# One token factor for two norms, and an attention's closing norm moved into the next projection

**Trace summary.** One profiled execution on the slowest core, in us unless ns is written; L12 is line 12 of the kernel. 1 busy time (PEld: TensorE's weight loads), 2 busy tenths in 40 slices (PEclk: granted clock), 3 DMA queues, 4 the chain that ended last, 5 costly groups with the idle time before them and its releaser, 6 DMA issues. The chain is left out here.

```text
span 4197.9 us, 69275 instructions
## 1 busy us (share of the span) xinstructions
PE 3823.1 (91%) x29032; PEld 3159.0 (75%) x29032; DVE 2178.1 (52%) x3642; ACT 1415.2 (34%) x2570; POOL 37.6 (1%) x49
## 2 busy tenths in 40 slices
PE   8999999999999899988888788899999989579998
PEld 6767777777767777767677677688888888468887
DVE  5675644444866544443556555443343365565444
ACT  3334532222335422232433444232122333453233
POOL 0000000000000000001000000000000000000000
PEclk9999999999999999999999999899999999689999
DMA  5342444433333444421011000212111220012222
GB/s 168 96 101 60 149 144 147 170 121 95 98 83 103 133 160 161 147 75 35 1 51 62 4 4 5 81 61 70 61 61 61 61 63 19 1 37 85 91 90 80
DMA packets 313959, 345.86 MB, mean 82 GB/s; under 512 B 23840, under 2 KB 289728, under 8 KB 307136
## 3 DMA queue, kind: packets, MB, share of 16 engines
q1 hardware_dynamic: 313664, 341.61, 25.6%
HBM read 318.77 MB, written 22.81 MB: 81 GB/s over the span
## 5 line engine op out<-in xcount | busy, mean ns | idle before, releaser
L290 DVE TENSOR_TENSOR weights_lo<-weight_ring,weights_hi 128x1024 fp32r<-128x1024 f32 x371 | 454.5, 1225 | 1298.4 <-ACT weights_hi L286 1298.2
L286 ACT ACTIVATE weights_hi<-weight_ring 128x1024 fp32r<-128x1024 f32 x371 | 392.7, 1059 | 1347.5 <-PE banks L337 1260.4
L337 PE MATMUL banks<-mlp_hidden_hi,weights_hi 128*128 128x512 f32 (+1 forms) x1280 | 478.6, 374 | 3.0 <-DVE mlp_hidden_lo L2415 3.0
L337 PE MATMUL banks<-mlp_hidden_lo,weights_hi 128*128 128x512 f32 (+1 forms) x1280 | 476.8, 372 | 0.0
L337 PE MATMUL banks<-mlp_hidden_hi,weights_lo 128*128 128x512 f32 (+1 forms) x1280 | 476.1, 372 | 0.0
L337 PE MATMUL banks<-normed_hi,weights_hi 128*128 128x258 f32 (+2 forms) x1328 | 444.6, 335 | 18.8 <-DVE diff_project_lo L643 9.3
L337 PE MATMUL banks<-mlp_lo,weights_hi 128*128 128x258 f32 (+2 forms) x1024 | 319.3, 312 | 0.0
L337 PE MATMUL banks<-normed_hi,weights_lo 128*128 128x258 f32 (+1 forms) x928 | 315.4, 340 | 2.7 <-issue 2.7
L337 PEld LDWEIGHTS banks<-normed_hi,weights_hi 128*128 128x128 f32 x1328 | 254.9, 192 | 48.6 <-issue 22.0
L337 PEld LDWEIGHTS banks<-mlp_hidden_hi,weights_hi 128*128 128x128 f32 x1280 | 240.5, 188 | 59.8 <-DVE mlp_hidden_lo L2415 7.6
L337 PEld LDWEIGHTS banks<-mlp_hidden_hi,weights_lo 128*128 128x128 f32 x1280 | 240.3, 188 | 46.6
(11 more groups left out here) (601 smaller groups left out, 7839.0 us busy)
## 6 DMA issues: line engine op xcount, KB each, us to landing
weight_ring<-in_w SPq DMA_DIRECT2D x64, 1024.0 KB, 5.3
mod_chunks<-in_mod_w SPq DMA_DIRECT2D x24, 2048.0 KB, 10.4
weight_ring<-in_w_in SPq DMA_DIRECT2D x42, 1024.0 KB, 5.4
weight_ring<-in_w_up SPq DMA_DIRECT2D x32, 1024.0 KB, 5.8
weight_ring<-in_w_down SPq DMA_DIRECT2D x32, 1024.0 KB, 5.0
weight_ring<-in_w_in SPq DMA_DIRECT2D x52, 512.0 KB, 4.2
weight_ring<-in_w_out SPq DMA_DIRECT2D x16, 1024.0 KB, 5.4
gate_logits_dram<-gates_staged SPq DMA_DIRECT2D x48, 256.0 KB, 4.5
```

The source lines that it names most:

```text
L286: act.activation(self.w_hi[:, t % 2], self._raw(t), ACT.Copy).then_inc(self.w_rounded, 1)
L290: dve.tensor_tensor(self.w_lo[:, t % 2], self._raw(t), self.w_hi[:, t % 2].bitcast(F32), ALU.subtract)\
L337: mm = pe.matmul(bank, a[:, k, :], b[:, k, t0:t0 + w], start=(k == 0 and n == 0), stop=(k == KD - 1 and n == 2))
```

**Timings so far.**

| what | value |
|---|---|
| median of 3 runs | 4202.71 us |
| the profiled execution, its own time and its span | 4199.96 us, 4197.9 us |
| TensorE (PE) busy | 3823.1 us, 91% |
| VectorE (DVE) busy | 2178.1 us, 52% |
| ScalarE (ACT) busy | 1415.2 us, 34% |
| first norm, 1843.40 to 1860.10: TensorE busy, clock | 3.95 of 16.70 us, 0.64 |
| attention's projection opening, 1860.10 to 1871.50 | 7.72 of 11.40 us, 0.62 |
| the same projection, 1898.00 to 1974.00 | 73.75 of 76.00 us, 1.00 |
| attention's end and closing norm, 2110.00 to 2140.00 | 17.75 of 30.00 us, 0.86 |
| transposes and the recurrent projection's opening, 2140.00 to 2155.00 | 9.38 of 15.00 us, 0.71 |
| the recurrent projection, 2155.00 to 2180.00 | 25.00 of 25.00 us, 1.00 |

**Computes.**

```python
def rms_norm(x, g):                      # EPS = 1e-6
    return x * lax.rsqrt(jnp.mean(x * x, axis=-1, keepdims=True) + EPS) * g

def first_block(...):
    for l in range(2):
        ...                              # three branches, merged into x
        h = rms_norm(x, g_mlp[l])
        x = x + jnp.square(jax.nn.relu(h @ w_up[l])) @ w_down[l]
    return rms_norm(x, g_final)          # "first norm"

def _ada(x, g, shift, scale):
    return rmsnorm(x, g) * (1.0 + scale) + shift

def second_block(x, c, ctx, ...):        # layer 0
    p_lat = _ada(x, norm1, sh1_l, sc1_l) @ w_in      # the first mixer's norm
    p_ctx = _ada(ctx, norm1, sh1_c, sc1_c) @ w_in
    # w_in columns 0..1535: diff attention, 1536..3327: recurrent (rwkv) branch
    #   diff attention closes with: o = rmsnorm(o, subln, eps=1e-5) * (1 - lam_init), per head
    #   recurrent branch opens with: f + (0.5 * (prev + nxt) - f) * mu     (token shift)
    x = x + g1_l * (concat(attention, recurrent) @ w_out)   # x is the normed x
    ...
```

**Modification.** The latent tokens are no longer multiplied by the first norm before the attention's projection. The last feed-forward of the first block also gathers two square sums per latent token, of x and of x times the final gain, and one per context token. From them the projection forms one factor for both norms, and uses the product of both gains. The multiplication of x itself moves into tiles 6 to 9 of the recurrent projection. The attention's squares, per-head sums, root, scaling and transposes, and the memsets, also move into the recurrent projection, as work beside its tiles. That projection rotates over three pairs of PSUM banks in place of four; bank 6 takes the transposes and bank 7 the widened factor. The fetch of its first weights is issued before the attention, whose probabilities now lie in the buffer of the mixer's output.

```diff
+class FinalSums:
+    def context_tile(self, dve, k):              # in up tiles 0..7 of the last quarter
+        ...
+        dve.tensor_tensor(self.spare[k % 2], x, x, ALU.mult).then_inc(self.bent, 1)
+        ...
+        dve.tensor_tensor(self.context, self.context, self.spare[k % 2], ALU.add).then_inc(self.totalled, 1)
+
+    def act(self, act, j, added, count):         # after the residual add of chunk j
+        act.wait_ge(added, count)
+        ...
+        act.activation(plain, x, ACT.Square)
+        act.activation(scaled, x, ACT.Square, scale=self.g_final(j)).then_inc(self.squared, 1)
+
+    def dve(self, dve, j):
+        ...
+            dve.tensor_tensor(self.plain, self.plain, plain, ALU.add)
+            dve.tensor_tensor(self.scaled, self.scaled, scaled, ALU.add).then_inc(self.gathered, 1)

+class TwiceNormed(Affine):
+    def columns(self, pe):                       # 2 + 4 + 4 sums over partitions
+        ...
+    def mean(self, dve):                         # five small steps in place of one
+        ...

 def affine_gemm(...,
-                settle=None, beside=None):
+                settle=None, beside=None, room=4, first=None):
 ...
-        return [ps[:, t % 4 * 2 + s, 0:w] ...]
+        return [ps[:, t % room * 2 + s, 0:w] ...]
 ...
-                    if t >= 4:
-                        pe.wait_ge(emptied, t - 3)
+                    if t >= room:
+                        pe.wait_ge(emptied, t - room + 1)
 ...
+                if first:
+                    first(dve)                   # the gains and the joint gain
                 rest(0)

-        # in diff_attention: the closing norm's block, then
-        to_channels(kit, "diff_y", y_tok, blocks, y, gain=..., early=following)
+class DiffEnd:
+    def scalar_first(self, act):
+        for b in range(self.BLOCKS):
+            act.activation(self.squares[:, b, :], self.y_tok[:, b, :], ACT.Square).then_inc(self.squared, 1)
+        ...
+    def vector_first(self, dve):                 # three memsets, six per-head sums, the mean
+        ...
+    def scalar(self, act, tile):
+        if tile == 0:
+            act.wait_ge(self.normed, 1)
+            act.activation(self.stats, self.stats, ACT.Sqrt).then_inc(self.rooted, 1)
+        if 5 <= tile < 11:
+            for b in range(tile - 5, tile - 4):
+                act.wait_ge(self.turned, b + 1)
+                act.activation(self.y[:, 0:4, b * P:(b + 1) * P],
+                               self.kit.ps[:, 6, :].rearrange("p (c n) -> p c n", c=4), ACT.Copy,
+                               scale=self.gain).then_inc(self.taken, 1)
+    def vector(self, dve, tile):
+        ...                                      # tile 1: reciprocal; tiles 2 to 4: scaling of two blocks each
+        if 6 <= tile < 10:
+            dve.wait_ge(self.widened, 1)
+            for k in range(2 * tile - 12, 2 * tile - 10):
+                x = self.x_lat[:, k, :]
+                dve.scalar_tensor_tensor(out=x, in0=x, scalar=self.g_final(k), in1=self.kit.ps[:, 7, :],
+                                         op0=ALU.mult, op1=ALU.mult)
+    def tensor(self, pe, tile):
+        ...                                      # tile 0: four matmuls widen the factor
+        if 5 <= tile < 11:
+            for b in range(tile - 5, tile - 4):
+                pe.wait_ge(self.scaled, b + 1)
+                if b >= 1:
+                    pe.wait_ge(self.taken, b)
+                for c in range(4):
+                    mm = pe.transpose(self.kit.ps[:, 6, c * P:(c + 1) * P], self.y_tok[:, b, c * P:(c + 1) * P],
+                                      self.kit.const("ident"))
+                mm.then_inc(self.turned, 1)

 # in second_block
-        norm(kit, "first_norm", x_lat, KD, SEQ, ...)
 ...
                     affine_gemm(kit, "rw_project", ...,
-                                low=True, settle=shift_tokens)
+                                low=True, settle=shift_tokens, beside=ending, room=3)
```

More of the change, by code:

```diff
@@ L400, in keep, with __init__, begin @@
         dve.wait_ge(self.placed, 1)
+class FinalSums:
+    def __init__(self, kit, x2, g_final, at):
+        self.kit, self.x2, self.g_final = kit, x2, g_final
+        self.plain, self.scaled, self.context = at[:, 0:SEQ], at[:, SEQ:2 * SEQ], at[:, 2 * SEQ:2 * SEQ + CTX]
+        self.spare = [at[:, 2 * SEQ + (n + 1) * CTX:2 * SEQ + (n + 2) * CTX] for n in range(2)]
+    def begin(self, slots):
+        self.slots = slots
+        self.squared, self.gathered, self.bent, self.totalled = (
+            self.kit.ph.sem(f"final_{s}") for s in ("squared", "gathered", "context_squared", "context_totalled"))
+    def context_tile(self, dve, k):
+        x = self.x2[:, k, 0:CTX]
+        if k == 0:
+            dve.tensor_tensor(self.context, x, x, ALU.mult).then_inc(self.totalled, 1)
+            return
+        if k >= 3:
+            dve.wait_ge(self.totalled, k - 1)
+        dve.tensor_tensor(self.spare[k % 2], x, x, ALU.mult).then_inc(self.bent, 1)
+        dve.wait_ge(self.bent, k)
+        dve.wait_ge(self.totalled, k)
+        dve.tensor_tensor(self.context, self.context, self.spare[k % 2], ALU.add).then_inc(self.totalled, 1)
+    def act(self, act, j, added, count):
+        act.wait_ge(added, count)
+        if j >= 3:
+            act.wait_ge(self.gathered, j - 2)
+        plain, scaled = (self.plain, self.scaled) if j == 0 else self.slots[j % 2]
+        x = self.x2[:, j, CTX:]
+        act.activation(plain, x, ACT.Square)
+        act.activation(scaled, x, ACT.Square, scale=self.g_final(j)).then_inc(self.squared, 1)
+    def dve(self, dve, j):
+        if j >= 1:
+            dve.wait_ge(self.squared, j + 1)
+            if j >= 2:
+                dve.wait_ge(self.gathered, j - 1)
+            plain, scaled = self.slots[j % 2]
+            dve.tensor_tensor(self.plain, self.plain, plain, ALU.add)
+            dve.tensor_tensor(self.scaled, self.scaled, scaled, ALU.add).then_inc(self.gathered, 1)
 class SquareSum:
@@ L706, in scale, with __init__, high_shift, low @@
         return ins
+class TwiceNormed(Affine):
+    def __init__(self, kit, name, x, gain, shift, hi, lo, row, slots, sums, made):
+        super().__init__(kit, name, x, T2, gain, shift, hi, lo, row, slots)
+        self.sums, self.made = sums, made
+        self.late = SEQ // P
+        self.kept = kit.stat[:, self.blocks:self.blocks + self.late]
+    def high_shift(self, act):
+        super().high_shift(act)
+        act.wait_ge(*self.made)
+    def low(self, dve, ks, given=False):
+        if 0 in ks:
+            dve.wait_ge(*self.made)
+        super().low(dve, ks, given)
+    def columns(self, pe):
+        early = self.blocks - self.late
+        ones = self.kit.const("ones")[:, 0:1]
+        sources = [(self.sums.context, early, 0), (self.sums.plain, self.late, early),
+                   (self.sums.scaled, self.late, self.blocks)]
+        for total, blocks, at in sources:
+            for b in range(blocks):
+                mm = pe.matmul(self.kit.ps[:, 7, at + b:at + b + 1], total[:, b * P:(b + 1) * P], ones, start=True, stop=True)
+        mm.then_inc(self.summed, 1)
+    def mean(self, dve):
+        early, n = self.blocks - self.late, self.blocks
+        bank = self.kit.ps[:, 7, :]
+        dve.wait_ge(self.summed, 1)
+        dve.tensor_scalar(self.stat[:, 0:early], bank[:, 0:early], 1.0 / D_MODEL, EPS, ALU.mult, ALU.add)
+        dve.tensor_scalar(self.kept, bank[:, early:n], 1.0 / D_MODEL, EPS, ALU.mult, ALU.add).then_inc(self.stepped, 1)
+        dve.wait_ge(self.stepped, 1)
+        dve.tensor_scalar(self.stat[:, early:n], self.kept, EPS * D_MODEL, None, ALU.mult).then_inc(self.stepped, 1)
+        dve.wait_ge(self.stepped, 2)
+        dve.tensor_tensor(self.stat[:, early:n], self.stat[:, early:n], bank[:, n:n + self.late], ALU.add)\
+            .then_inc(self.stepped, 1)
+        dve.wait_ge(self.stepped, 3)
+        dve.tensor_scalar(self.stat[:, early:n], self.stat[:, early:n], 1.0 / D_MODEL, None, ALU.mult)\
+            .then_inc(self.stepped, 1)
+    def root(self, act):
+        every = self.kit.stat[:, 0:self.blocks + self.late]
+        act.wait_ge(self.stepped, 4)
+        act.activation(every, every, ACT.Sqrt).then_inc(self.rooted, 1)
+    def invert(self, dve):
+        every = self.kit.stat[:, 0:self.blocks + self.late]
+        dve.wait_ge(self.rooted, 1)
+        dve.reciprocal(every, every).then_inc(self.stepped, 1)
+    def widen(self, pe):
+        pe.wait_ge(self.stepped, 5)
+        super().widen(pe)
@@ L717, in banks @@
     def banks(t):
-        return [ps[:, t % 4 * 2 + s, 0:w] for s, (_, w) in enumerate(affine.spans(t in latent_only))]
+        return [ps[:, t % room * 2 + s, 0:w] for s, (_, w) in enumerate(affine.spans(t in latent_only))]
     with Split(kit, name, affine.tokens, low_place=affine.lo, high_place=affine.hi, fetch=fetch) as split:
@@ L2134, in layer_pack, with first_block @@
     return pack
```

(116 more changed lines are left out.)

**Estimate beforehand.** The kernel was taken as a chain of phases, TensorE nearly full in the two projections and nearly idle between. 4203 - 14 - 16 + 48 + 6 + 5 = 4232 us, range 4212 to 4254.

**Outcome.** Run time went up by 0.65%.

The kernel with the change took 4229.95 us (median of 4 runs, 4224.53 to 4232.67) against 4204.07 us before (4 runs): a ratio of 1.0065, 95% interval 1.0051 to 1.0079. It is slower by 26 us. The profiled execution took 4230.6 us, with a span of 4229.0 us and a mean granted clock of 0.955 (0.961 before).

The account below looks back on a forecast made before the run.

Parts of the forecast that it names:

- First norm removed: Before and in the attention's projection: VectorE reaches the first weights sooner; with square sums gone and a feed-forward tail, 14 us saved.
- Attention's closing blocks removed: Between VectorE's last attention output and the recurrent projection's first weights: of 17 us, 16 us saved.
- TensorE waiting for the copy: Recurrent projection, tiles 6 to 10: TensorE waits for ScalarE's copy behind the store, 8.4 us once, 9.8 us four times: 48 us.
- Transposes: Recurrent projection: six groups of transposes on TensorE at 1 us each add 6 us.
- Lower clock: Some restarts of TensorE after waiting may meet a lower clock: about 5 us added.
- The way in which it would have ended faster: Recurrent projection: the tiles' other waits already cover the copy, only the transposes remain, 4179 us; faster given 0.12.
- The rival: Recurrent projection: three pairs of banks and VectorE's longer turns hold TensorE, not the copy's place; no chance given.

**Why the prediction was right.**

The forecast was 4232 us, slower; measured were 4229.95 us, 0.65% above before (interval 0.51 to 0.79%). The main cause of the loss is the one it named: in the recurrent projection TensorE stands 46.3 us, in five waits of 8.2 to 9.5 us, before the transposes of a block, until ScalarE has copied the previous block out of the one bank, and ScalarE issues that copy behind the store of the tile. With the copy alone issued ahead of the weights' rounding, the waits fell to 1.7 us and the kernel became faster than before (ratio 0.9938, interval 0.9921 to 0.9954).

The steps of the sum, one by one:

- **First norm removed, 14 us foreseen: 16.7 us by the two traces.** VectorE reached the weights of the attention's projection 14.4 us earlier, after a feed-forward tail of 2.1 us in place of the 3 us assumed. From there to the attention's last output 2.2 us more were saved, against a net 1.5 us assumed; that they come from the square sums missing in the projection is likely, but not shown by a run. With this half of the change alone the kernel ran 15.6 us below before (ratio 0.9967, interval 0.9953 to 0.9981).
- **Attention's closing blocks removed, 16 us foreseen: 15.9 us.** The stretch between the attention's last output and the next projection's weights went from 17.7 to 1.7 us.
- **TensorE waiting for the copy, 48 us foreseen: 46.3 us.** It was worked out as a chain from single rows: rounding, low weights, token shift, scaling, store, copy, with two multiplications of x in four of the five tiles. With those multiplications moved to later tiles the waits fell to 41.0 us, 5.3 us less, where four times 1.4 us had been counted for them. With the copy put between the rounding and the store they were 9.1 us.
- **Transposes, 6 us foreseen: about 4 us.** This term was mis-sized. A group of four took 0.75 us from its start to the next product behind a wait, and 0.35 us at full clock, which makes five times 0.75 and one of 0.35. The 1 us each had been read from VectorE's first wait, of 1.4 us, in the old block of transposes; that wait also held the start of the block.
- **Lower clock, 5 us foreseen: about 10 us.** This term was mis-sized the other way; it had been put without a row to size it from. While TensorE waited, the granted clock averaged 0.68 to 0.70. In the transposes behind the first wait it was 0.50, the lower of its two levels (1.2 GHz), and in the products of that tile it averaged 0.80. They took 10.65 us against 8.4 us at 1.00 (2.4 GHz), and some 2 us too much in each of the five tiles. With waits of only 1.8 us between tiles (the copy between the rounding and the store) the clock stayed at 1.00, and these 10 us were not paid. The page "TensorE: Matmul & The Clock Gate" of the Trainium skill, section "HAM oscillation — how this bites in real kernels", describes such a pattern for bursts that wait for DMA: behind every wait the next burst starts at the lower rate. The trace agrees, with 0.50 behind the first wait here, though these waits are for ScalarE.

Waits, transposes and clock make 46.3 + 4 + 10 = 60 us; the projection grew by 60.9 us. That the two errors in size, 2 us too much and 5 us too little, and the 2.7 us too little for the first norm nearly cancel is luck; the size of the wait is not. Up to the projection's end the sum is -16.7 - 15.9 + 60.9 = +28.3 us against 29 us foreseen; behind it the profiled executions drift apart by another 2.8 us, most of it in the preparation of the recurrent scan (last section). The steps are read from one execution of each kernel, and these two lie 31.1 us apart, where the medians differ by 26 us.

The way in which it would have ended faster, if the copy did not hold TensorE, was priced at 4179 us, 24 us below the time of before that it started from. The kernel with the copy issued first comes near that, 28.6 us below before. So the price was right to some 5 us, and its condition was not met by the change as made.

The rival, that three pairs of PSUM banks in place of four or VectorE's longer turns slow the projection, is refuted: with both kept and only the attention's closing steps put back into blocks of their own, the projection took 128.6 us, as before (128.8 us).

**What to carry to other kernels.**

Work put beside a stream of tiles must be checked for what it waits on, not for the room that its engine has: here ScalarE and VectorE had idle time, but one copy stood behind the tile's evacuation (the emptying of its PSUM banks) in ScalarE's order, and TensorE's products of the next tile stood behind transposes that wait for that copy: 46.3 us in five tiles. Read from the rows how long after a tile its evacuation really ends (here VectorE's scaling ended 6.3 us after the tile's products, ScalarE's store 7.5 us and the copy behind it 8.1 us, where a tile takes 8.5 us); whatever is freed only after it, and needed at the head of the next tile, costs that time. A copy that frees a single bank belongs ahead of the waits of the next turn: moving this one instruction was worth about 55 us, from 26 us above before to 28.6 us below. Whether a second bank for the transposes would do as well was not tried.

**What the runs showed of the hardware that was not expected.**

- The time of a stretch that no kernel here touched differed from profile to profile. From its first instruction to VectorE's first product with the banks, the preparation of the recurrent scan took 32.7 us before, at a granted clock of 0.80, and 34.6 us after, at 0.74. It took 37.9 us with the copy first (0.68), 37.8 us with the multiplications of x moved later (0.69), 33.8 us with the copy between rounding and store (0.80), and 33.1 us with the attention's closing steps in blocks of their own (0.75); one profile each. The two longest have the lowest clock, but 33.8 us at 0.80 stands against 33.1 us at 0.75, so the clock is not all of it. In all six the projection's last full tiles had run at 1.00 just before. Why the clock differed was not settled; some 5 us of a profile's difference can come from there.
- The transposes followed the clock: a single one took 421 ns (median of 24) in the kernel after, where 20 of the 24 ran behind a wait, and 272 ns with the copy first, at a clock of 1.00.
